# Second mixer's input projection by Strassen's seven products in 15 of its 16 blocks

## The chip, the cores and the metric
One core of one Trainium2 chip. The metric is device time in microseconds of one execution, the median of several runs. All data are float32; matmuls run on float32 split into a high part (rounded to float32r) and a low part (what the rounding left).

## The reference, cut to what matters
```python
# D_MODEL=1024, SEQ=512, DEC_BATCH=8 (so T = 520 columns), D_SC=2048
def short_conv_mixer(h, buf, w_in, conv_w, w_out):     # layer 1
    proj = h @ w_in                                    # (520,1024) @ (1024,8192)
    bg, cg, xin, z = four slices of 2048 columns of proj
    conv, new_buf = causal_dwconv(cg * xin, buf, conv_w)   # 3 taps
    y = bg * conv * jax.nn.silu(z)
    return y @ w_out, new_buf                          # (520,2048) @ (2048,1024)
# reference(): layer 0 is an SSD mixer, layer 1 this one, each
# x + mixer(rmsnorm(x)); a final rmsnorm. All caches are outputs too.
```
The change concerns `proj = h @ w_in` of this mixer and what follows it up to `y`.

## The kernel before
Channels lie on the 128 partitions, the 520 positions (512 of the prompt, 8 samples) in the free dimension, in two halves of TH = 260. `hhi` and `hlo` hold the high and low part of the normalised input as 8 tiles (k) of 128 channels. The row scale r1 of the RMSNorm of layer 1 isn't in them yet: it is multiplied in after the projection (r1 into z, r2 = r1*r1 into cg).

The second mixer runs 16 blocks, one for each 128 of its 2048 channels. A block has four parts in the order z, cg, xin, bg. A part (`project`, L1807, matmul L1817) is 8 k x 3 passes (whi*hhi, whi*hlo, wlo*hhi) x 2 halves = 48 matmuls of 128x128 weights on 260 columns, into a pair of PSUM banks of its own. The second mixer begins when the first one's output parts run out; the first block waits tile by tile for `hhi` and `hlo`, and ahead of its fourth part TensorE sums squares (L2109) in banks 6 and 7, which ScalarE must have read (`logs`, L512) before that part begins.

Weights: SyncE loads 128x1024 into one of two `raw` slots (L305) when the high and low part of the chunk two earlier are made; ScalarE copies it to `whi` (`high`, L527); VectorE subtracts to get `wlo` (`low`, L1064). There are four slots of `whi` and `wlo`.

VectorE's block (L1646 on) evacuates PSUM with products by r1, r2 and u, weighs the silu (L1666), applies three taps (L1674, L1679), and multiplies into a y tile (L1683 to L1692). ScalarE's block makes the four high parts and the silu (L1025). GpSimd has no work in this mixer. In the first mixer it makes products and sums of SBUF tiles (L435, L442, L463) beside VectorE.

Each engine has one queue, in the program's order. The first mixer's order is written out by hand; in the second, TensorE, VectorE and ScalarE run their blocks in hardware loops (`Fori`) and meet at semaphores. After the blocks TensorE turns the convolution's tails and runs the output projection (L2081), 16 chunks of 48 matmuls, with the y tiles split as the weights are.

Of the kernel before, what the change touches and what calls it, by code (L numbers as in the profile page):

```python
# [47 lines left out]
RAW, SLOT = 2, 4  # L48
# [34 lines left out]
OUT1 = IN1 + 4 * TILES  # L83
# [3 lines left out]
def hybrid_step(nc, ins, outs):  # L87
    x_prompt, x_sample = ins["x_prompt"], ins["x_sample"]

    with ExitStack() as ctx:  # L90
# [21 lines left out]
        raw = sb("raw", [P, RAW, 1024])  # L112
# [7 lines left out]
        thx = sb("thx", [P, T])  # L120
        xs = sb("xs", [P, 2, T])
# [3 lines left out]
        abc = sb("abc", [P, 2, SEQ])  # L125
        em = sb("em", [P, 2, SEQ])
# [29 lines left out]
        eps = sb("eps", [P, 2])  # L156

# [70 lines left out]
        row_t, row_c, par_t, par_c = sem("row_t"), sem("row_c"), sem("par_t"), sem("par_c")  # L228
# [30 lines left out]
        u_done, cg_free, xin_free, z_free, bg_free = (sem(n) for n in ("u_done", "cg_free", "xin_free", "z_free", "bg_free"))  # L259
        cs1_done, tail1_done, tap1, sl_done, slr_done, c2_done = (sem(n) for n in ("cs1_done", "tail1_done", "tap1", "sl_done", "slr_done", "c2_done"))  # L260
        wf_done, fin_tr, fin_ev, col_sq, col_rms, y_st = (sem(n) for n in ("wf_done", "fin_tr", "fin_ev", "col_sq", "col_rms", "y_st"))
        direct_st = sem("direct_st")

# [11 lines left out]

        def y_slot(r):
# [3 lines left out]
        def y_slot_free(eng, r):  # L280
            if r >= TILES:
# [5 lines left out]
            if r >= 4:  # L287
# [7 lines left out]
        def _(sp):  # L295
# [28 lines left out]
            def load_out(base, w):  # L324
                with sp.Fori(0, 2) as half:
                    for c in range(8):
                        load(half * 8 + (base + c), c, w[:, 2 * c:2 * c + 2, ds(sp.snap(half * 512), 512)])

            with sp.Fori(0, TILES) as j:
                for m, part in enumerate((3, 1, 2, 0)):  # L330
                    load(j * 4 + (IN1 + m), m, w_in1[:, :, ds(sp.snap(j * P + part * DI), P)])
            load_out(OUT1, w_out1)


# [158 lines left out]

        @block.scalar
        def _(act):
# [88 lines left out]
            def copy_cache():  # L584
                act.wait_ge(par_t, 1)
                for i in range(2):
# [3 lines left out]
                    if i == 0:  # L590
                        act.activation(colB[:, :], bank[4][:, 288:368], ACT.Copy).then_inc(par_c, 1)
# [379 lines left out]
            def out_phase(base):  # L971
# [31 lines left out]
            act.wait_ge(stat_mm, GROUPS + 1)  # L1003
# [1172 lines left out]
```

## Time and profile before
| | us |
|---|---|
| runs: median (lowest to highest) of 3 | 912.42 (909.78 to 912.77) |
| profiled execution: span, first to last instruction | 906.4 |
| TensorE busy | 881.7 |
| VectorE busy | 608.0 |
| ScalarE busy | 403.6 |
| GpSimd busy | 147.1 |
| second mixer, first part to last matmul of the blocks | 428.7 to 799.9 |
| output projection of the second mixer | 800.9 to 893.1 |

The durations below come from the one profiled execution, whose own time is known by its span alone. The 6.0 us between span and median lie outside the instructions. A busy TensorE doesn't mean that it runs at its peak; the chain of waits tells which work the end hangs on. In a row of the timeline an operation's duration holds what it waits for after it is started, not only its work.

### The profile page before, as it was taken

What the parts mean: (1) busy time and instruction counts of PE and PEld (TensorE: products, weight loads), DVE (VectorE), ACT (ScalarE), POOL (GpSimd) and SP (SyncE); (2) the same over time, 40 slices, a digit from 0 to 9 for tenths busy, and PEclk for the clock granted to TensorE, in tenths of its full rate; (3) what the DMA queues carried; (4) which work ended last, traced back from release to release, by engine and by line L of the source; (5) the groups of instructions that cost most, each with busy time, mean ns of one, the idle gap of its engine ahead of it and who ended that gap; (6) DMA issues with size and microseconds to landing.
All of it is one profiled execution on the core that took longest, in us unless ns stands there. A gap on an engine that the chain in (4) does not pass through costs nothing.

```text
span 906.4 us, 19336 instructions
## 1 busy us (share of the span) xinstructions
PE 881.7 (97%) x7385; PEld 870.2 (96%) x7385; DVE 608.0 (67%) x1039; ACT 403.6 (45%) x757; POOL 147.1 (16%) x95
## 2 busy tenths in 40 slices
PE   5999999999999999999999999999999999999996
PEld 5899999999999999989999999999999999999996
DVE  4579999969996999977575444544454555564533
ACT  6568677546855587643522222222211122253334
POOL 5404621433133404630000000000000000000000
PEclk9999999999999999999999999999999999999999
DMA  7336537644655366513343333333333333222212
GB/s 174 108 103 213 169 94 217 186 121 123 209 145 170 115 172 201 166 33 117 97 140 93 93 93 93 93 93 93 93 93 93 91 87 86 91 86 94 93 44 95
DMA packets 162993, 108.00 MB, mean 119 GB/s; under 512 B 5000, under 2 KB 155152, under 8 KB 162368
## 3 DMA queue, kind: packets, MB, share of 16 engines
q1 hardware_dynamic: 123876, 76.15, 28.7%
q10 hardware_dynamic: 38756, 30.61, 11.0%
q0 software_dynamic: 304, 0.48, 0.3%
q8 instruction: 35, 0.57, 0.3%
q14 instruction: 22, 0.18, 0.1%
HBM read 95.35 MB, written 12.14 MB: 119 GB/s over the span
## 4 chain that ended last, share of the span: by engine, by line
PE 76%; DVE 7%; issue 2%; ACT 2%; DMA 1%; DVEq 0%; POOLq 0%; POOL 0%; ACTq 0%
PE pair L1817 34%; PE bank L1817 20%; PE pair L1877 8%; PE pair L2081 5%; PE bank L2081 5%; DVE acc L1194 1%; PE bank L1970 1%; PE bank L1955 1%; PE bank L1719 1%; PE bank L1987 1%; DVE ybuf L1224 1%; DVE wlo L1064 1%; ACT em L711 1%; DMA abc<-a_rows 1%; DMA sample<-in_state_ssm 0%
## 5 line engine op out<-in xcount | busy, mean ns | idle before, releaser
L527 ACT ACTIVATE whi<-raw 128x1024 fp32r<-128x1024 f32 x136 | 143.7, 1057 | 353.9 <-PE bank L1817 137.3
L1817 PE MATMUL pair<-hhi,whi 128*128 128x260 f32 x1136 | 231.7, 285 | 0.2 <-DVE acc L1194 0.2
L1817 PE MATMUL pair<-hhi,wlo 128*128 128x260 f32 x1136 | 229.2, 283 | 0.0
L1817 PE MATMUL pair<-hlo,whi 128*128 128x260 f32 x1136 | 228.7, 283 | 0.0
L1064 DVE TENSOR_TENSOR wlo<-raw,whi 128x1024 fp32r<-128x1024 f32 x132 | 162.2, 1232 | 24.2 <-ACT whi L527 21.8
L1817 PEld LDWEIGHTS pair<-hhi,whi 128*128 128x128 f32 x1136 | 175.5, 189 | 1.9 <-DVE acc L1194 1.0
L1817 PEld LDWEIGHTS pair<-hlo,whi 128*128 128x128 f32 x1136 | 175.6, 189 | 0.0
L1817 PEld LDWEIGHTS pair<-hhi,wlo 128*128 128x128 f32 x1136 | 175.4, 189 | 0.0
L1817 PE MATMUL bank<-hhi,whi 128*128 128x260 f32 x512 | 103.1, 282 | 0.9 <-ACT sqs L512 0.9
L1817 PE MATMUL bank<-hhi,wlo 128*128 128x260 f32 x512 | 103.2, 283 | 0.0
L1817 PE MATMUL bank<-hlo,whi 128*128 128x260 f32 x512 | 103.0, 283 | 0.0
L1817 PEld LDWEIGHTS bank<-hhi,whi 128*128 128x128 f32 x512 | 78.9, 188 | 1.3 <-ACT sqs L512 1.3
L1817 PEld LDWEIGHTS bank<-hhi,wlo 128*128 128x128 f32 x512 | 78.9, 188 | 0.0
L1817 PEld LDWEIGHTS bank<-hlo,whi 128*128 128x128 f32 x512 | 78.7, 188 | 0.0
L442 POOL TENSOR_TENSOR sample<-sample 128x1024 f32<-128x1024 f32 x16 | 48.9, 3058 | 86.0 <-DVE sample L1362 86.0
L1194 DVE SCALAR_TENSOR_TENSOR acc<-pair,colA,acc 128x512 f32<-128x512 f32 (+1 forms) x72 | 54.1, 752 | 6.7 <-ACT acc L654 5.0
L1877 PE MATMUL pair<-yhi,whi 128*128 128x260 f32 x256 | 53.7, 291 | 2.2 <-DVE ylo L1233 2.0
L1877 PE MATMUL pair<-yhi,wlo 128*128 128x260 f32 x256 | 52.1, 285 | 0.0
L1877 PE MATMUL pair<-ylo,whi 128*128 128x260 f32 x256 | 51.9, 284 | 0.0
L1877 PEld LDWEIGHTS pair<-yhi,whi 128*128 128x128 f32 x256 | 40.0, 192 | 3.2 <-issue 3.1
L711 ACT ACTIVATE em<-abc,acol 128x128 f32<-128x128 f32 x128 | 39.2, 390 | 3.1 <-DMA abc<-a_rows 3.1
L783 ACT ACTIVATE sample<-sample,dcch 128x128 f32<-128x128 f32 x128 | 39.2, 390 | 2.8 <-issue 1.8
(256 smaller groups left out, 1306.7 us busy)
## 6 DMA issues: line engine op xcount, KB each, us to landing
raw<-in_sc_w_in SPq DMA_DIRECT2D x64, 512.0 KB, 4.0
raw<-in_ssd_w_in SPq DMA_DIRECT2D x40, 512.0 KB, 4.1
abc<-a_rows ACTq DMA_DIRECT2D x16, 512.0 KB, 4.2
sample<-in_state_ssm ACTq DMA_DIRECT2D x16, 512.0 KB, 4.4
out_new_ssm_s<-sample ACTq DMA_DIRECT2D x16, 512.0 KB, 4.9
raw<-in_ssd_w_out SPq DMA_DIRECT2D x16, 512.0 KB, 3.8
raw<-in_sc_w_out SPq DMA_DIRECT2D x16, 512.0 KB, 3.5
sample<-bc_rows ACTq DMA_DIRECT2D x4, 1024.0 KB, 6.2
```

Source lines behind the costliest of these rows:

```text
L442: pool.tensor_tensor(tdec, st[:, q % 2, :].rearrange("p (b n) -> p b n", n=NS), bcbc[:, :, 1, :], ALU.mult).then_inc(t2_done, 1)
L527: act.activation(whi[:, slot, :], raw[:, slot % RAW, :], ACT.Copy).then_inc(hi_done, 1)
L711: e = act.activation(em[:, h, c * Q:(c + 1) * Q], abc[:, h, c * Q:(c + 1) * Q], ACT.Relu, scale=-1.0, bias=acol[:, c, 2 * i + h:2 * i + h ...
L783: d = act.activation(s, s, ACT.Copy, scale=dcf[:, i * NB + b:i * NB + b + 1])
L1064: dve.tensor_tensor(wlo[:, slot, :], raw[:, slot % RAW, :], whi[:, slot, :].bitcast(F32), ALU.subtract).then_inc(lo_done, 1)
L1194: t = dve.scalar_tensor_tensor(acc[:, 0:n], pair[p][:, COL0 - PRE0 + k:COL0 - PRE0 + k + n], cw0(k, tile), acc[:, 0:n], ALU.mult, ALU.add)
L1224: dve.scalar_tensor_tensor(y, y, colB[:, w:w + 1], sqs[:, g, :], ALU.mult, ALU.mult).then_inc(ys_done, 1)
L1719: return pe.matmul(dst, src, ident[0:n, 0:n], is_transpose=True, start=True, stop=True)
L1817: mm = pe.matmul(b, w[:, slot, k * P:(k + 1) * P], h[:, k, cols], start=(k == 0 and i == 0), stop=(k == KT - 1 and i == 2))
L1877: mm = pe.matmul(half(p, hb), w[:, slot, k * 256 + part * P:k * 256 + (part + 1) * P], y[:, k, hb * TH:(hb + 1) * TH], start=(k == 0 and i ...
L1955: mm = pe.matmul(bank[5][:, c * P:(c + 1) * P], Bs[:, c, :], xdd[:, c, :], start=True, stop=True)
L2081: mm = pe.matmul(bank[2 * i + hb][:, 0:TH], w[:, c % SLOT, kk * 512 + i * P:kk * 512 + (i + 1) * P], y[:, hb * TH:(hb + 1) * TH], start=(c ...
```

## The change
Blocks 1 to 15 take their four row tiles as two pairs (`ROWS`): z with cg for an even pair, bg with xin for an odd one. A pair is a product of weights (2 row tiles x 2 halves of k) by h (2 halves of k x 2 halves of positions), made by Strassen's scheme in Winograd's form: 7 products of 4 k tiles, 84 matmuls of 260 columns in place of 96. Block 0 stays as it was (`first_block`).

- The weight blocks' sums S1 to S4 are made by GpSimd, 4 additions of 128x512 per pair. ScalarE makes the high parts: A (1024 wide, used by two products), A22 and the four sums (512 wide). VectorE makes the low parts of A, S2, S4 and A22; GpSimd those of S1 and S3.
- The sums of h (T1 to T4, 128x1040) are made once: ScalarE writes h32 in full precision (8 copies), GpSimd makes the four mixes, ScalarE and VectorE split them into `fhi`, `flo` and part of `hhi`, `hlo`.
- Partial sums that are needed twice are copied out of PSUM by ScalarE (`snapshot`, 4 per pair), so TensorE can go on accumulating in the bank; VectorE adds them to what stands in PSUM (`corner11`, `corner12`) or to each other (`corner22`).
- Two raw slots become four, loaded per pair; loops over blocks are unrolled on all engines. In the output projection the tails are turned between tiles of the first chunks.

```diff
+PAIRS = 2 * (TILES - 1)
+ROWS = (3, 1), (0, 2)
@@ sync: load of a pair
+            def load_pair(p):
+                if p == 1:
+                    sp.wait_ge(hi_done, IN1 + 4 + SLOT)
+                    ...
+                elif p > 1:
+                    pair_used(p - 2)
+                for row in (1, 0):
+                    slot = raw_of(p, row)
+                    col = ROWS[p % 2][row] * DI + (p // 2 + 1) * P
+                    sp.dma_start(raw[:, slot, :]..., w_in1[:, :, col:col + P]).then_inc(raw_in[slot], 16)
+            def pair_used(p):
+                sp.wait_ge(form_hi, 6 * (p + 1))
+                sp.wait_ge(form_lo, 4 * (p + 1))
+                sp.wait_ge(sum_done, 4 * (p + 1))
@@ gpsimd
+            def add(p, f, x, y):
+                pool.tensor_tensor(sums[f], x, y, ALU.add).then_inc(sum_done, 1)
+            def form_low(p, f):
+                pool.wait_ge(form_hi, 6 * p + HIGH[f])
+                pool.tensor_tensor(form_of(wlo, f), sums[f], form_of(whi, f).bitcast(F32), ALU.subtract).then_inc(form_lo_p, 1)
+            sum_1(0); sum_3(0); sum_2(0)          # on one line here
+            pool.wait_ge(h32_done, KT)
+            pool.tensor_tensor(T3, B22, B12, ALU.subtract).then_inc(mix_done, 1)
+            pool.tensor_tensor(T2, T3, B11, ALU.add).then_inc(mix_done, 1)
+            pool.tensor_tensor(T1, B11, B12, ALU.subtract).then_inc(mix_done, 1)
+            sum_4(0)
+            pool.tensor_tensor(T4, T2, B21, ALU.subtract).then_inc(mix_done, 1)
+            for p in range(PAIRS):
+                form_low(p, "S1")
+                if p + 1 < PAIRS:
+                    sum_1(p + 1)
+                form_low(p, "S3")
+                if p + 1 < PAIRS:
+                    sum_3(p + 1)
+                    sum_2(p + 1)
+                    sum_4(p + 1)
@@ scalar
+            for b in range(2):
+                act.wait_ge(st_st[b], 16 * 9)
+            for k in range(KT):
+                act.activation(h32[:, k, :], xT[:, k, :], ACT.Copy, scale=colB[:, n1 + k:n1 + k + 1]).then_inc(h32_done, 1)
+            form_high(0, "A"); form_high(0, "S2"); form_high(0, "S1")
+            act.wait_ge(stat_mm, GROUPS + 1)
             logs(parts, D)
             roots(parts, rs_done, GROUPS + 1)
             load_table(SILU)
+            mix_high(0); mix_high(1); mix_high(2)
+            form_high(0, "S3"); silu_z1(0); form_high(0, "S4"); form_high(0, "A22"); mix_high(3)
+            for p in range(PAIRS):
+                snapshot(p, "s")
+                if p % 2:
+                    silu_z1(p // 2 + 1)
+                form_high(p + 1, "A")
+                snapshot(p, "t")
+                form_high(p + 1, "S2")
+                snapshot(p, "y")
+                form_high(p + 1, "S1")
+                snapshot(p, "u")
+                form_high(p + 1, "S3"); form_high(p + 1, "S4"); form_high(p + 1, "A22")
+                ...
@@ vector
+            def block1(j):
+                p = 2 * j - 2
+                corner11(p, zr[:, 0:TH])
+                next_low1(p + 1, "A"); next_low1(p + 1, "S2")
+                corner22(p, u[:, TH:T])
+                dve.tensor_tensor(u[:, TH:T], u[:, TH:T], r2[:, TH:T], ALU.mult)
+                corner12(p, zr[:, TH:T])
+                dve.tensor_tensor(zr, zr, r1, ALU.mult).then_inc(zr_done, 1)
+                next_low1(p + 1, "S4")
+                dve.tensor_tensor(u[:, 0:TH], bank[3 * (p % 2)][:, 0:TH], r2[:, 0:TH], ALU.mult).then_inc(c21_done, 1)
+                cache_row(j)
+                next_low1(p + 1, "A22")
+                p += 1
+                corner11(p, bg[:, 0:TH])
+                weigh_silu(j)
+                next_low1(p + 1, "A"); next_low1(p + 1, "S2")
+                corner22(p, xin2)
+                dve.tensor_tensor(row[:, PRE1 + TH:PRE1 + SEQ], xin2[:, 0:SEQ - TH], u[:, TH:SEQ], ALU.mult)
+                dve.tensor_tensor(dec[:, :, PRE1], xin2[:, SEQ - TH:TH], u[:, SEQ:T], ALU.mult)
+                corner12(p, bg[:, TH:T])
+                next_low1(p + 1, "S4")
+            def end_block(j):                     # p = 2 * j - 1
+                dve.tensor_tensor(row[:, PRE1:PRE1 + TH], bank[3 * (p % 2)][:, 0:TH], u[:, 0:TH], ALU.mult).then_inc(c21_done, 1)
+                next_low1(p + 1, "A22")
+                conv1(j)                          # the three taps and c2, as before
+                dve.tensor_tensor(y_tile1(j), bg[:, :], c2, ALU.mult).then_inc(bg_free, 1)
@@ tensor
+            def product(p, f, part, which, hi, lo, first):
+                pe.wait_ge(form_hi, 6 * p + HIGH[f])
+                pe.wait_ge(form_lo_p ..., 2 * p + LOW_P[f])   # S1, S3; form_lo for the others
+                for k in range(4):
+                    cols = slice(part + k * P, part + (k + 1) * P)
+                    for i, (w, h) in enumerate(((whi, hi), (whi, lo), (wlo, hi))):
+                        mm = pe.matmul(bank[3 * (p % 2) + which][:, 0:TH], form_of(w, f)[:, cols], h[:, k, :], ...)
+                mm.then_inc(product_done, 1)
+            # pair_products(p): A, A (second half), S2, S1, S3, S4, A22, with
+            # snap_done ahead of S2 (s), S3 (t), S4 (y) and A22 (u)
```

## Rows read from the trace of the kernel before

**Rows 1.** The page's head and part 1: busy us, share, instructions.
```profile
span 906.4 us, 19336 instructions
PE 881.7 (97%) x7385; PEld 870.2 (96%) x7385; DVE 608.0 (67%) x1039; ACT 403.6 (45%) x757; POOL 147.1 (16%) x95
```
**Rows 2.** Chain of waits, 395 to 500 us: start, us, what, matmuls.
```profile
477.16 11.53 PE pair L1817 x96
```
**Rows 3.** Windows: stretch, length, busy (count) per engine, clock, DMA share, GB/s.
```profile
523.07:780.00 256.93, 256.93 (x2141) 256.93 (x2141) 130.49 (x246) 53.61 (x56) 0.00 (x0) 1.00 0.31 92
```
**Rows 4.** Groups by form, 480 to 830 us: busy, mean ns, idle before.
```profile
L1064 DVE TENSOR_TENSOR wlo<-raw,whi 128x1024 fp32r<-128x1024 f32 x60 | 73.4, 1224 | 13.6 <-ACT whi L527 12.1
...
L1679 DVE SCALAR_TENSOR_TENSOR acc<-ext,colB,acc 128x536 f32<-128x536 f32 x28 | 21.8, 777 | 1.8
L1666 DVE TENSOR_TENSOR thx<-th,sqs 128x520 f32<-128x520 f32 x14 | 9.7, 693 | 0.0
...
L1025 ACT ACTIVATE th<-zh 128x520 f32<-128x520 f32 x14 | 8.8, 627 | 0.0
L1674 DVE TENSOR_SCALAR acc<-ext,colB 128x536 f32<-128x536 f32 x14 | 7.0, 499 | 1.8
...
L978 ACT ACTIVATE em<-bank 80x256 f32<-80x256 f32 x1 | 0.4, 364 | 0.0
```
**Rows 5.** Timeline, VectorE and GpSimd, 103 to 110 and 343 to 348 us: start, duration.
```profile
104.48 2.41 POOL L442 TENSOR_TENSOR sample<-sample 128x1024 f32<-128x1024 f32 x1 [2.90 <-DVE sample L1362]
104.77 3.20 DVE L1288 TENSOR_TENSOR em<-em,turned 128x1024 f32<-128x1024 f32 x1 [0.36 <-ACT em L719]
106.85 2.29 POOL L463 TENSOR_TENSOR sqs<-sqs,sqb 128x520 f32<-128x520 f32 x1
...
343.40 1.22 DVE L1064 TENSOR_TENSOR wlo<-raw,whi 128x1024 fp32r<-128x1024 f32 x1
343.97 2.41 POOL L435 TENSOR_TENSOR sample<-sample,dtx 128x1024 f32<-128x1024 f32 x1 [2.17 <-DMA sample<-bc_rows]
344.54 2.92 DVE L1288 TENSOR_TENSOR em<-em,turned 128x1024 f32<-128x1024 f32 x1
```
**Rows 6.** The same view, 85 to 88 us.
```profile
85.28 1.90 POOL L435 TENSOR_TENSOR sample<-sample,dtx 128x1024 f32<-128x1024 f32 x1 [0.36 <-issue]
85.92 1.29 DVE L1322 TENSOR_SCALAR ybuf<-xs,dch 128x8 f32<-128x8 f32 x1
```
**Rows 7.** The same view, 118.7 to 120.5 us.
```profile
119.00 0.55 DVE L1334 TENSOR_TENSOR yob<-bank,turned 128x384 f32<-128x384 f32 x1
119.07 1.32 POOL L463 TENSOR_TENSOR sqs<-sqs,sqb 128x520 f32<-128x520 f32 x1
```
**Rows 8.** Timeline, ScalarE and TensorE, 442 to 449 us.
```profile
442.17 0.39 ACTq L791 DMA_DIRECT2D out_new_ssm_s<-sample  x1
...
447.20 0.85 ACT L512 ACTIVATE sqs<-bank,eps 128x260 f32<-128x260 f32 x2 [4.42 <-PE bank L2109]
...
448.10 0.50 PE L1817 MATMUL bank<-hhi,whi 128*128 128x260 f32 x2 [0.94 <-ACT sqs L512]
```
**Rows 9.** DMA issues, 425 to 470 us: count, KB each, us to landing.
```profile
raw<-in_sc_w_in SPq DMA_DIRECT2D x9, 512.0 KB, 4.1
```
**Rows 10.** Timeline of ScalarE, 430 to 432 us.
```profile
430.70 0.73 ACT L809 ACTIVATE hhi<-xT,colB 128x520 fp32r<-128x520 f32 x1 [2.03 <-DVEq L1252]
431.33 0.62 ACT L818 ACTIVATE sqb<-xT 128x520 f32<-128x520 f32 x1
```
**Rows 11.** Timeline of TensorE, 799 to 801 us.
```profile
800.90 0.50 PE L2081 MATMUL pair<-yhi,whi 128*128 128x260 f32 x2 [0.59 <-DVE ylo L1644]
```
**Rows 12.** Window 20 to 25 us, and the timeline of TensorE there.
```profile
20.00:25.00 5.00, 5.00 (x34) 5.00 (x34) 3.14 (x6) 3.39 (x7) 3.39 (x3) 0.75 0.39 105
...
19.13 0.63 PE L1800 MATMUL pair<-hlo,whi 128*128 128x260 f32 x2
19.56 0.64 PE L1800 MATMUL pair<-hhi,whi 128*128 128x260 f32 x2
```

More of the change, by code:

```diff
@@ L322, in _ @@
                     load(n, n, w_in0[:, :, col:col + P])
[L324 to L332, printed above, removed]
+            for m, part in enumerate(ROWS[0] + (2, 0)):
+                load(IN1 + m, IN1 + m, w_in1[:, :, part * DI:part * DI + P])
@@ L1695, in _, with form_low @@
-            with dve.Fori(0, STEPS) as J:
-                block1(J, 0)
-            for b in range(2):
-                dve.wait_ge(st_st[b], 16 * 9)
-            with dve.Fori(0, STEPS - 1) as J:
-                block1(J, 1)
-            block1(STEPS - 1, 1, 4)
+            def form_low(p, f):
+                dve.wait_ge(form_hi, 6 * p + HIGH[f])
+                src = sums[f] if f in SUM else raw[:, raw_of(p, 0), :] if f == "A" else raw[:, raw_of(p, 1), 512:1024]
+                dve.tensor_tensor(form_of(wlo, f), src, form_of(whi, f).bitcast(F32), ALU.subtract).then_inc(form_lo, 1)
@@ L2093, in part, with first_block @@
+            def first_block():
+                for m in range(4):
+                    if m < 2:
                         pe.wait_ge(res_add, ADDED[GROUPS, "o3", m] + 1)
[L2094 removed]
+                    elif m == 2:
                         pe.wait_ge(xd_done, TILES)
                         pe.wait_ge(tail_c, 1)
[L2097 to L2099 removed]
@@ L2100, in block1 @@
-                pe.wait_ge(cg_free, j + 1)
-                part(1)
-                pe.wait_ge(xin_free, j + 1)
-                part(2)
-                if first:
-                    pe.wait_ge(xsum_done, 7)
-                    pe.wait_ge(ln_done, GROUPS)
-                    for half in range(2):
-                        mm = pe.matmul(bank[6 + half][:, 0:TH], ones[:, :], sqs[:, 0, half * TH:(half + 1) * TH], start=True, stop=True)
-                    mm.then_inc(stat_mm, 1)
-                    pe.wait_ge(ln_done, GROUPS + 1)
@@ L2112, in block1 @@
-                pe.wait_ge(bg_free, j + 1)
-                part(3)
-            block1(0, first=True)
-            with pe.Fori(1, TILES) as j:
-                block1(j)
-            pe.wait_ge(tail1_done, TILES)
-            pe.wait_ge(xin_free, TILES + 1)
-            tf1 = tail1[:, :, :].rearrange("p r t -> p (r t)")
-            for i in range(2):
-                mm = transpose(bank[5][0:80, i * P:(i + 1) * P], tf1[:, i * 80:(i + 1) * 80])
-            mm.then_inc(tail_t, 1)
-            out_phase(OUT1)
+                    else:
+                        pe.wait_ge(xsum_done, 7)
+                        pe.wait_ge(ln_done, GROUPS)
+                        for half in range(2):
+                            mm = pe.matmul(bank[6 + half][:, 0:TH], ones[:, :], sqs[:, 0, half * TH:(half + 1) * TH], start=True, stop=True)
+                        mm.then_inc(stat_mm, 1)
+                        pe.wait_ge(ln_done, GROUPS + 1)
@@ L2128, in back @@
+            first_block()
+            for p in range(PAIRS):
+                pair_products(p)
+            out_phase()
             def back(t, hb):
```

503 lines of the change are left out of this document (389 added, 114 removed).

## The prediction
> **What bounds the kernel now.** I began with the page's totals: TensorE is busy for 97% of a span of 906.4 us [rows 1]. The chain of waits then shows that almost all of the chain's TensorE share is the line of the projections, and that in the second mixer it goes through nothing else: 96 matmuls take 11.53 us [rows 2], in each of the pieces of that length. That is 0.1201 us for each, at the full granted clock, and in the stretch from 523 to 780 us VectorE is busy for 130 of 257 us, ScalarE for 54 and GpSimd for 0 [rows 3]. So the stage of 16 blocks is bound by TensorE, and fewer matmuls pay only as long as the other three engines can feed it. The median of the runs, 912.42, is 6.0 us over the profiled span; I add those 6.0 at the end.
>
> **What TensorE gains.** One block is 4 x 48 = 192 matmuls; 15 blocks become two pairs each. A pair is 7 products x 4 k x 3 passes = 84 matmuls of the same 260 columns, where it was 96. 12 x 0.1201 = 1.44 us less in each of 30 pairs, 43.2 in all: a block takes 20.2 us of TensorE instead of 23.07 (346.0 for 15 blocks). More waits in front of a product cost nothing: the first block already waits twice per 6 matmuls and keeps its pace. Unrolling costs nothing either: the first mixer is unrolled and keeps 0.12.
>
> **ScalarE per pair.** One copy of 1024 (1.06), five of 512 (at most 0.62, by the silu of 520), four PSUM copies of 260 (0.36, by a copy of 256) and half a silu [rows 4]: 5.9 us of 10.1. Not a bound, but its order is: each snapshot stands behind a `form_high`, and that behind GpSimd's sum.
>
> **VectorE and GpSimd share something.** This decides the case. In the first mixer GpSimd and VectorE run side by side, so I looked at single instructions that overlap. At 104.77 VectorE starts a product of two SBUF tensors that takes 3.20 us; its like takes 1.22. GpSimd was in its own operation until 106.89, and 106.85 + 1.1 is 107.97, where the 3.20 ends. GpSimd's next addition, queued at 106.85, takes 2.29 instead of 1.31: it waited for VectorE until 107.97. At 343.97 GpSimd comes 0.65 us before VectorE's `wlo` ends and takes 2.41 instead of 1.90, and VectorE's next takes 2.92 [rows 5]. A tensor_scalar of 8 elements takes 1.29 us and ends with GpSimd's operation [rows 6]. Operations with one operand in PSUM aren't touched: 0.55 beside GpSimd's 1.32 [rows 7]. I went through every overlap from 40 to 400 us: none of two SBUF operands runs beside a GpSimd operation. So these operations exclude each other, whole instruction by whole instruction, and take turns when both have work.
> The Trainium skill says the same (SBUF — State Buffer, section "SBUF: two separate sides"): the port pair that both use is an exclusive lock, held for the whole instruction, by a VectorE operation with two SBUF inputs or in a 2-port mode against a GpSimd operation that reads SBUF. By this rule the change is slower; without it it would be the fast rival below; the rows agree with it (3.20 against 1.22).
>
> **The port's account for one new block (two pairs).** GpSimd: per pair 4 additions and 2 low parts of 512. An addition of 520 takes 1.31 undisturbed [rows 7], and 1.17 from handover to end (109.14 - 107.97) [rows 5]; for 512 I take 1.15 as floor and 1.29 as ceiling. 12 x 1.15 = 13.8 us (15.5).
> VectorE, with durations less about 0.12 that lies outside the hold (1.22 against 1.1): 2 low parts of 1024 at 1.10 = 2.2; 6 low parts of 512 at 0.56 = 3.4; zr, weighted silu, c2 and y, of 512 to 520, at 0.57 = 2.3; 4 of 260 with both operands in SBUF (two corners 22, u, row) at 0.30 = 1.2; two taps at 0.66 = 1.3; the first tap (tensor_scalar) 0.38; seven small ones 0.4 [rows 4]. Sum 11.1. What reads PSUM (corners 11 and 12, two products from PSUM: 6 x 0.34 = 2.0) needs no port.
> Port: 13.8 + 11.1 = 24.9 us per block, more than the 20.2 of TensorE and more than the 23.07 of today. That is the floor even if the port never stands idle. Before, GpSimd used it for nothing here.
>
> **A real block.** It can't be packed: when VectorE asks, it waits for up to a GpSimd operation. VectorE's own starts sum to 14.1 us (the above at start-to-start times, some 0.06 longer each, with the 2.0). With GpSimd's 12 in turn at 1.2 that is 28.5, less the 2.0 that run beside them: 26.5. I also walked one block, taking turns. Places where neither wants the port remain: GpSimd's next sum needs a new `raw`, whose load waits for VectorE's `A22` low part and lands 4.1 us later (row 1; the trace has 4.1 for such a load [rows 9]) or some 6 (row 0); and GpSimd's low part of S1 waits for ScalarE. Together some 1.3. That is 27.8 us per block; TensorE then stands about 7 us before the odd pair's first product, for `form_lo` of A, which VectorE makes only after the end of the block (conv, y). 15 x 27.8 = 417.0, +71.0 over 346.0. I take 27.8; the ends are 24.9 and 31 (another 2 us of idle port, and the clock, below).
>
> **The entry.** ScalarE's new work stands ahead of `logs`, and TensorE's fourth part waits for those. Today `logs` start at 447.20 and TensorE resumes at 448.10 [rows 8]. Now: the last store of a state is issued at 442.17 and lands about 4.1 us later, as other transfers of 512 KB do [rows 8, 9], then 8 copies into h32 at 0.63 (430.70 to 431.33) [rows 10], one high part 1.0 and two of 0.55 (starts of 0.96 and 0.55 apart), then logs 0.85: 446.3 + 5.0 + 2.1 + 0.85 = 454.3. +6.2. Then GpSimd does four mixes of 1040 (2.4 each), which need h32, and only then sums and low parts; VectorE's mix lows, conv and the rest (some 12 us) want the same port. ScalarE's snapshots of pair 0 stand behind `mix_high(3)`, that behind the fourth mix. Pair 0 ends 5.8 us late with no port in the way and some 13 with it; against a steady block of 27.8 I take +7.
> The SP queue isn't a bound: pair 0 loads into fresh slots right behind part 3, pair 1 waits for the first block's highs as before.
>
> **The exit.** The transposes of the tails no longer stand ahead of the output projection, where TensorE stands idle for 0.6 us now [rows 11]: -0.6. The last pair makes no sums (-4.7 of port) but 1024-wide low parts and four y low parts (+3.9): even. The 16 output chunks stay at TensorE's pace.
>
> **Sum.** 906.4 + 71.0 + 6.2 + 7.0 - 0.6 = 990.0; with 6.0: 996 us.
>
> **Rivals.**
> A, the port nearly packed. For it: both queues mostly have work, and the holds are as measured. Against it: orders are fixed, and each `raw` is asked for late. At 25.3 per block: +33.5, entry +10.2, exit -0.6: 955 us.
> B, TensorE's clock falls as well. After a pause the granted clock was 0.75 in the stretch 20 to 25 us, and two matmuls came each 0.43 us (0.215 for one, 1.2 GHz) instead of 0.24 [rows 12]. If the pause of 7 us brings that in each block, some 16 matmuls cost 0.095 more, 1.5 us, plus what follows late in the port: 29.7 per block, +99.5, entry +13.2: 1024 us. Against it: part of it is covered, since the port works on meanwhile.
> C, faster: no exclusion of weight in this stage, because GpSimd's work falls where VectorE waits for TensorE. Then the pair stage runs at TensorE's 10.1 us. VectorE's 14.1 and GpSimd's 15.5 both fit under 20.2 singly. 906.4 - 43.2 + 6.2 + 5.8 - 0.6 = 874.6, with 6.0: 881 us. It decides as soon as less than 20.2 us per block of both together want the port; the account says 24.9, and that sum leaves out nothing that could shrink by 4.7. Only if the exclusion were not general (another tile, another type) could it come; the `wlo` form itself is among the blocked ones [rows 5].
> That the change doesn't do what it says: the count of matmuls falls by 360 in any case.
>
> **Chances.** Forecast (970 to 1010) 0.52; A 0.22; B 0.17; C 0.07; between C and A 0.02. C is the whole of faster; within 0.3% 0.01 (about what a measurement of this kernel can tell from no change); slower 0.92. The range is from just below A's middle to above B: 945 to 1040.
>
> **What would show it.** Right: GpSimd busy about 30 x 6 operations, many well over 1.29 us; VectorE low parts of 512 with a mean over 0.9 instead of 0.6; a block of 26 to 30 us; TensorE idle before each odd pair with VectorE's `wlo` as releaser; TensorE's fourth part of the first block at about 454; output projection at 0.12 per matmul. Wrong: a block near 20.2 us, or low parts at 0.6 beside GpSimd; a stall of TensorE with ScalarE's snapshots or a DMA behind it would say that the order and not the port decides.

## The result, and the profile after

The changed kernel takes 986.23 us (median of 4 runs, 985.75 to 986.78), the kernel before 911.60 beside it (909.78 to 912.77): a ratio of 1.083, 95% interval 1.081 to 1.085. 996 was predicted, with a range of 945 to 1040. The profiled execution spans 985.0 us against 906.4 [rows 1], 78.6 more. (The medians lie 74.6 apart. In every execution that has both numbers the time is 1.7 to 1.9 us over the span, so of the 6.0 between 906.4 and 912.42 some 4 mean only that the profiled execution of the kernel before was a short one.)

The page's head, part 1 and the chain's first line; after them the window that answers to [rows 3]:

```profile
span 985.0 us, 19060 instructions
PE 879.4 (89%) x7025; PEld 862.6 (88%) x7025; DVE 820.9 (83%) x1163; ACT 512.9 (52%) x1009; POOL 419.7 (43%) x279
...
PE 50%; DVE 24%; issue 9%; ACT 4%; POOL 3%; DMA 1%; ACTq 0%; DVEq 0%; POOLq 0%
```
```profile
527.00:850.00 323.00, 268.63 (x1984) 266.04 (x1983) 300.51 (x355) 136.33 (x249) 202.31 (x143) 0.88 0.29 79
```

The 360 matmuls fewer are there, and yet TensorE is busy for as long as before (879.4 against 881.7): the granted clock is 0.88 in the pair stage, where it was 1.00. VectorE is busy for 300.5 of 323 us; it was for half of the time. A quarter of the chain is VectorE's.

Groups of VectorE and GpSimd by form, 500 to 860 us, which answer to [rows 4 and 7] (busy, mean ns, idle before):

```profile
L1866 DVE TENSOR_TENSOR wlo<-raw,whi 128x1024 fp32r<-128x1024 f32 x26 | 41.4, 1593 | 0.0
L1913 DVE SCALAR_TENSOR_TENSOR acc<-ext,colB,acc 128x536 f32<-128x536 f32 x28 | 34.9, 1245 | 0.5
L1866 DVE TENSOR_TENSOR wlo<-sqb,whi 128x512 fp32r<-128x512 f32 x26 | 30.5, 1173 | 0.2
L1907 DVE TENSOR_SCALAR acc<-ext,colB 128x536 f32<-128x536 f32 x14 | 21.5, 1537 | 0.0
...
L1917 DVE TENSOR_TENSOR thx<-thx,acc 128x8 f32<-128x8 f32 x13 | 15.1, 1161 | 0.0
...
L1966 DVE TENSOR_TENSOR ext<-pair,zh 128x260 f32<-128x260 f32 x13 | 5.4, 416 | 0.0
```
```profile
L579 POOL TENSOR_TENSOR em<-em,raw 128x512 f32<-128x512 f32 x27 | 41.0, 1520 | 21.9 <-DVE wlo L1866 21.9
...
L619 POOL TENSOR_TENSOR wlo<-em,whi 128x512 fp32r<-128x512 f32 x27 | 37.1, 1375 | 59.2 <-ACT whi L1161 59.1
```

The first tap, 499 ns before, takes 1537, though it reads only one tensor; the product of 8 columns takes 1161. The product that reads PSUM (L1966) takes 416 and isn't touched. All six of GpSimd's forms are above the 1.29 us of an undisturbed one, in the mean.

One handover from block to block, VectorE, then GpSimd, then TensorE, on one clock:

```profile
642.13 1.25 DVE L1917 TENSOR_TENSOR thx<-thx,acc 128x8 f32<-128x8 f32 x1
643.41 1.72 DVE L1972 TENSOR_TENSOR ybuf<-bg,thx 128x520 f32<-128x520 f32 x1
645.05 0.41 DVE L1950 TENSOR_TENSOR zh<-pair,sqs 128x260 f32<-128x260 f32 x1
645.39 1.95 DVE L1866 TENSOR_TENSOR wlo<-raw,whi 128x1024 fp32r<-128x1024 f32 x1
```
```profile
641.89 1.46 POOL L579 TENSOR_TENSOR em<-raw 128x512 f32<-128x512 f32 x1 [0.98 <-DMA raw<-in_sc_w_in]
643.31 1.26 POOL L619 TENSOR_TENSOR wlo<-sample,whi 128x512 fp32r<-128x512 f32 x1
644.72 1.54 POOL L579 TENSOR_TENSOR sample<-raw 128x512 f32<-128x512 f32 x1
```
```profile
642.61 0.28 PE L2460 MATMUL pair<-hhi,wlo 128*128 128x260 f32 x1
647.48 0.56 PE L2460 MATMUL pair<-hhi,whi 128*128 128x260 f32 x1 [4.60 <-DVE wlo L1866]
647.83 0.42 PE L2460 MATMUL pair<-hlo,whi 128*128 128x260 f32 x1
648.05 0.42 PE L2460 MATMUL pair<-hhi,wlo 128*128 128x260 f32 x1
```

Read the ends: GpSimd's 641.89 ends at 643.35, and with it VectorE's 8 columns (643.38). GpSimd's next ends at 644.57; y, which waited behind it, ends at 645.13, 0.56 later: that is its own length. GpSimd's operation from 644.72 waited for y in turn and ends at 646.26, and VectorE's low part of A 1.08 later. Meanwhile TensorE stands idle for 4.60 us and comes back at 1.2 GHz: 0.217 us per matmul instead of 0.12, for 24 of them. All of these pauses together, 425 to 990 us (total, times, longest):

```profile
PE pair L2460 <- DVE wlo L1866: 63.4, 14, 5.7
```

The period of a block is read from the first product of each (corner 11 of an even pair: first and last start):

```profile
L1950 DVE TENSOR_TENSOR zh<-pair,sqs x15: 414/416/423, 483.6 to 865.2; 128x260 f32<-128x260 f32 x15
```

(865.2 - 483.6) / 14 = 27.26 us. Before it was 23.07. So 15 x 4.19 = 62.9 of the 78.6 are the blocks', and 15.7 are entry and exit. This counts 15 blocks as the prediction does; only 14 intervals lie between the two rows. The last of them takes 28.8 us, and VectorE makes four low parts of y in it for the output projection; the other 13 take 27.14 in the mean and run from 25.1 to 28.3.

### The profile page after: what moved, and what is told of

The parts are those of the page before. It is cut to its first block, busy times and chain, and to the rows that moved or that the text cites. A ratio compares the mean times of both kernels' runs of the same rounds, so it can differ in the third digit from the quotient of the medians.

```text
span 985.0 us, 19060 instructions
## 1 busy us (share of the span) xinstructions
PE 879.4 (89%) x7025; PEld 862.6 (88%) x7025; DVE 820.9 (83%) x1163; ACT 512.9 (52%) x1009; POOL 419.7 (43%) x279
## 3 DMA queue, kind: packets, MB, share of 16 engines
q1 hardware_dynamic: 123876, 76.15, 27.2%
## 4 chain that ended last, share of the span: by engine, by line
PE 50%; DVE 24%; issue 9%; ACT 4%; POOL 3%; DMA 1%; ACTq 0%; DVEq 0%; POOLq 0%
PE pair L2130 13%; PE pair L2460 10%; PE pair L2190 7%; PE bank L2460 6%; DVE wlo L1866 6%; PE pair L2401 5%; PE bank L2401 4%; DVE acc L1913 3%; DVE acc L1907 2%; DVE thx L1917 2%; DVE ext L2002 1%; DVE acc L1411 1%; PE bank L2283 1%; PE bank L2268 1%; PE bank L2032 1%
## 5 line engine op out<-in xcount | busy, mean ns | idle before, releaser
L2460 PE MATMUL pair<-hhi,whi 128*128 128x260 f32 x360 | 112.7, 313 | 72.9 <-DVE wlo L1866 63.4
L2130 PE MATMUL pair<-hhi,whi 128*128 128x260 f32 x656 | 135.2, 288 | 0.6 <-DVE acc L1411 0.6
L2460 PE MATMUL pair<-fhi,whi 128*128 128x260 f32 x300 | 85.6, 285 | 2.3 <-POOL wlo L619 1.7
L2460 PE MATMUL pair<-flo,whi 128*128 128x260 f32 x300 | 84.9, 283 | 0.0
L2460 PE MATMUL pair<-fhi,wlo 128*128 128x260 f32 x300 | 84.9, 283 | 0.0
L676 ACT ACTIVATE whi<-raw 128x1024 fp32r<-128x1024 f32 x60 | 63.1, 1053 | 41.2 <-DMA raw<-in_ssd_w_in 34.5
L1177 ACT ACTIVATE sqs<-pair 128x260 f32<-128x260 f32 x60 | 23.2, 387 | 117.0 <-PE pair L2460 117.0
L1161 ACT ACTIVATE whi<-raw 128x1024 fp32r<-128x1024 f32 (+1 forms) x60 | 50.7, 845 | 62.8 <-PE pair L2460 45.1
L1866 DVE TENSOR_TENSOR wlo<-raw,whi 128x1024 fp32r<-128x1024 f32 (+1 forms) x60 | 78.1, 1302 | 2.1
L1281 DVE TENSOR_TENSOR wlo<-raw,whi 128x1024 fp32r<-128x1024 f32 x56 | 69.2, 1243 | 5.8 <-ACT whi L676 5.2
L619 POOL TENSOR_TENSOR wlo<-em,whi 128x512 fp32r<-128x512 f32 x30 | 42.3, 1409 | 62.4 <-ACT whi L1161 62.2
```

The lines of the kernel that those rows point to most:

```text
L619: pool.tensor_tensor(form_of(wlo, f), sums[f], form_of(whi, f).bitcast(F32), ALU.subtract).then_inc(form_lo_p, 1)
L676: act.activation(whi[:, slot, :], raw[:, slot % RAW, :], ACT.Copy).then_inc(hi_done, 1)
L1161: act.activation(form_of(whi, f), src, ACT.Copy).then_inc(form_hi, 1)
L1177: act.activation(snap_in[what], bank[3 * (p % 2) + which][:, 0:TH], ACT.Copy).then_inc(snap_done, 1)
L1281: dve.tensor_tensor(wlo[:, slot, :], raw[:, slot % RAW, :], whi[:, slot, :].bitcast(F32), ALU.subtract).then_inc(lo_done, 1)
L1866: dve.tensor_tensor(form_of(wlo, f), src, form_of(whi, f).bitcast(F32), ALU.subtract).then_inc(form_lo, 1)
```

## The experiments

The period and the entry of each run are read in the same way: the period from that row (the mean of 14 intervals, with the last of them by itself beside it), the entry from TensorE's stop behind the first block's third part to pair 0's corner 11. TensorE's stop itself lies at 445.9 to 452.3 us in these profiled executions, though the first mixer is the same in all. Times are in us; the kernel before took 909.5 to 911.6 beside them.

| kernel | median | period | last interval | entry |
|---|---|---|---|---|
| changed kernel | 986.2 | 27.26 | 28.8 | 37.7 |
| e1_write_only | 894.9 | 20.59 | 28.6 | 35.7 |
| e9_one_input | 897.4 | 20.59 | 28.2 | 35.7 |
| e2_low_a_first | 981.1 | 26.28 | 26.5 | 37.4 |
| e5_lows_on_vector | 955.5 | 24.74 | 27.8 | 35.0 |
| e3_all_on_vector | 941.9 | 23.96 | 27.2 | 36.3 |
| e8_keep_busy | 978.2 | 26.56 | 27.8 | 38.7 |
| e7_logs_first | 988.4 | 27.04 | 28.0 | 40.4 |
| e11_mixes_on_vector | 981.9 | 26.84 | 29.0 | 32.8 |
| e6_vector_tuned | 910.4 | 22.10 | 28.5 | 29.2 |
| e12_roots_first | 897.1 | 21.44 | 28.0 | 25.2 |

In every row but e2's the last interval lies between 27.2 and 29.0 us, whatever the period is. In e1 the 12 intervals from the second on are 20.09 and the last is 28.56: VectorE waits 5.94 us in it for ScalarE's high parts of y,

```profile
771.19 2.53 DVE L1876 TENSOR_TENSOR ylo<-ybuf,yhi 128x520 fp32r<-128x520 f32 x4 [5.94 <-ACT yhi L1211]
```

and TensorE then stands idle for 5.4. So a fast version (e1, e9, e12) pays 7 to 8.5 us once, near its end, that its blocks don't show.

The theory: two engines that take turns at one resource set the block. Its rivals: GpSimd's latency, VectorE's order, TensorE's clock.

**e1_write_only: GpSimd keeps its places and its time, but reads nothing**

```diff
-                pool.tensor_tensor(sums[f], x, y, ALU.add).then_inc(sum_done, 1)
+                # three memsets of 512, 512 and 256 columns, each behind the one before
+                write_only(sums[f]).then_inc(sum_done, 1)
```


> GpSimd's six operations per pair stay in their places and keep their waits, but from pair 2's sums and pair 1's low parts on each is three memsets (512, 512 and 256 columns) of the same destination, so GpSimd only writes; the sums and the low parts of S1 and S3 are left out. Theory (the port is held against VectorE by GpSimd's reading operations): VectorE's low parts of 512 fall from 0.96 to 1.17 us back to 0.6, and a block from 27.34 us to 20.5 to 22: 15 x 5.3 to 6.8 less, 885 to 905 us. If GpSimd's writes alone hold the port too, VectorE's operations stay stretched and the block depends on how long the memsets are. Rival (GpSimd's own latency from a raw block to a sum sets the block): if the three memsets are about as long as an addition, nothing changes, about 985 us. Rival (the order in VectorE's queue, low part of A behind taps and y): little changes, 970 us or more.

Measured 894.9 (ratio 0.982, 0.979 to 0.986). By form, 500 to 830 us:

```profile
L588 POOL MEMSET wlo<- 128x512 f32 x108 | 57.0, 528 | 26.7 <-ACT whi L1176 23.6
...
L1881 DVE TENSOR_TENSOR wlo<-raw,whi 128x512 fp32r<-128x512 f32 x28 | 19.3, 690 | 3.3 <-ACT whi L1176 3.3
...
L1881 DVE TENSOR_TENSOR wlo<-sqb,whi 128x512 fp32r<-128x512 f32 x27 | 18.6, 688 | 3.1 <-ACT whi L1176 3.1
...
L1922 DVE TENSOR_SCALAR acc<-ext,colB 128x536 f32<-128x536 f32 x15 | 12.2, 816 | 0.0
```

GpSimd is nearly as busy as in the changed kernel (407.7 us against 419.7), and each of its operations takes about 1.5 us, so it comes no sooner; but VectorE's low parts are back at 0.69 from 1.17, and the intervals of 20.09 are TensorE's own pace (20.2). That rules out GpSimd's latency and VectorE's order: what costs the time is that GpSimd reads.

Writing isn't free of it altogether. The first tap (L1922, one tensor read) takes 0.82 us here and 0.49 in e3, where GpSimd does nothing beside it, and the two small copies behind it (0.16 in e3) end with a pair of memsets:

```profile
700.97 1.28 POOL L588 MEMSET sample<- 128x512 f32 x2
```
```profile
701.71 0.57 DVE L1923 COPY cst<-ext 128x2 f32<-128x2 f32 x1
701.77 0.52 DVE L1924 COPY cst<-ext 128x8 f32<-128x8 f32 x1
```

The ends are 702.25, 702.28 and 702.29. So the memsets leave VectorE's low parts alone, but not its operations on one tensor. Only the tap delays what stands behind it, by 0.35 us per block, and that costs nothing here.

**e9_one_input: copies instead of additions**

```diff
-                pool.tensor_tensor(sums[f], x, y, ALU.add).then_inc(sum_done, 1)
+                pool.tensor_copy(sums[f], y).then_inc(sum_done, 1)
```


> From pair 2's sums and pair 1's low parts on, each of GpSimd's operations is a copy of 512 columns, one SBUF tile to another: it reads one operand instead of two (the sums and the low parts of S1 and S3 are left out). It tells what of a GpSimd operation holds VectorE up. If any reading holds the port, for as long as the operation lasts: VectorE's low parts of 512 stay over 0.9 us, and the block shrinks only by how much shorter a copy is than an addition (1.15): 930 to 986 us. If only two operands read at once do it: low parts at 0.69, block at 20.1, about 893 us as in the write-only run.

Measured 897.4 (0.986, 0.983 to 0.989). Timelines of GpSimd and VectorE:

```profile
700.02 0.82 POOL L582 COPY em<-raw 128x512 f32<-128x512 f32 x1 [0.36 <-DMA raw<-in_sc_w_in]
...
702.27 1.08 POOL L582 COPY em<-raw 128x512 f32<-128x512 f32 x1
```
```profile
700.39 0.72 DVE L2007 TENSOR_TENSOR ext<-cst,zh 128x252 f32<-128x252 f32 x1
...
701.86 1.01 DVE L1872 TENSOR_TENSOR wlo<-sqb,whi 128x512 fp32r<-128x512 f32 x1
...
702.80 0.42 DVE L1972 TENSOR_TENSOR ext<-pair,zh 128x260 f32<-128x260 f32 x1
```

Neither line of the expectation held as a whole. One operand read excludes VectorE too: the 252 columns take 0.72 instead of 0.42, the low part 1.01 instead of 0.69, and GpSimd's copies behind it 1.08 instead of 0.62. But a copy holds for only 0.48 us from handover to end (702.87 to 703.35), less than half of an addition's 1.15, and for 0.62 with its start. Even 12 x 0.6 = 7.2 is, with VectorE's 11.1, 18.3 us per block, less than the 20.2 of TensorE: the same exclusion costs nothing in time. It is the sum that decides, as rival C of the prediction said.

**e2_low_a_first: VectorE's order**

```diff
@@ vector, conv1(j)
                 dve.wait_ge(tap1, j * 3 + 3)
+                if 0 < j < TILES - 1:
+                    corner11(2 * j, zr[:, 0:TH])
+                    next_low1(2 * j + 1, "A")
+                    next_low1(2 * j + 1, "S2")
                 dve.wait_ge(slr_done, j + 2)
```


> Only VectorE's order changes: for blocks 1 to 14 the next pair's corner11 and the low parts of A and S2 stand ahead of the convolution's last product and of y, instead of behind them. TensorE then gets the even pair's first forms some 2 to 4 us earlier. Theory (the port is the limit of a block): the sum of the holds is still 24.9 us per block, so the block goes from 27.34 to no less than 25: 950 to 986 us, and the pause of TensorE turns up before another product. Rival (VectorE's order is what makes TensorE wait): the block falls to 21 to 23, 890 to 920 us. Rival (the fall of TensorE's clock after its pause makes the block long): a shorter pause keeps the clock, 24 matmuls of each block come 0.095 us sooner, 2.3 us per block, 950 us, and the granted clock of 500 to 850 us is 1.00 instead of 0.88.

Measured 981.1, and the waits have moved (TensorE's, 425 to 990 us, then ScalarE's, 500 to 850 us: total, times, longest):

```profile
PE pair L2465 <- ACT sqs L1177: 50.5, 14, 4.1
...
PE pair L2465 <- DVE wlo L1866: 6.4, 8, 1.4
```
```profile
ACT th L1190 <- DVE zh L1992: 74.1, 13, 6.1
```

The wait for the low part of A, 63.4 us in 14 times in the changed kernel, is nearly gone, and 50.5 us of another stand in its place: z, which now stands behind the low parts and y on VectorE, comes late, ScalarE's silu waits for it, and behind the silu stands the snapshot that TensorE needs. The order that TensorE seemed to wait for is worth 1 us per block, 26.28 against 27.26. (Another order might do better; this one moved the silu's wait too.)

**e3_all_on_vector and e5_lows_on_vector: less on GpSimd, more on VectorE**

```diff
@@ gpsimd (e3 leaves it pair 1's sums and pair 0's low parts; e5 all sums)
-            for p in range(PAIRS):
-                form_low(p, "S1")
-                ...
@@ vector, in the pair's order
+                low_v(p + 1, "S1")
+                sum_v(p + 2, "S1")            # e3 alone, and S3, S2, S4
```


> VectorE makes the sums from pair 2 on and the low parts of S1 and S3 from pair 1 on; GpSimd has nothing from pair 1 on. Theory (exclusion): VectorE's own starts of 14.1 us per block plus 12 more of 512 columns at 0.6 = 21.3, a block of 21.5 to 22.5 instead of 27.34: 15 x 4.8 to 5.8 less, 900 to 914 us, though VectorE does 7.2 us more work per block. With no exclusion VectorE would be no better off for GpSimd's absence: its busy time in a block would rise by 7.2 us over the 25.4 of today, to 32 us or more: 1050 us. GpSimd's latency as the limit would also expect a gain, so this run doesn't tell that rival apart; the write-only run does.

> The point between: GpSimd keeps the four sums of a pair, VectorE makes the low parts of S1 and S3. Theory (exclusion, in turns): VectorE 14.1 + 4 x 0.62 = 16.6, GpSimd 8 x 1.2 = 9.6, less the 2.0 that run beside: 24.2, with idle port 24.5 to 25.5 per block: 943 to 958 us. Each operation taken from GpSimd is then worth about 0.6 us per block. Rival (GpSimd's latency): GpSimd's chain per pair falls by a third and the block meets TensorE's, 20.5 to 22: 885 to 905 us.

e5: 955.5 (1.049, 1.045 to 1.052), period 24.74, as expected. e3: 941.9 (1.034, 1.030 to 1.037), slower than expected by 28, though VectorE's work isn't stretched any more. Its waits, 500 to 800 us, and one row by form:

```profile
DVE em L1886 <- DMA raw<-in_sc_w_in: 15.9, 12, 2.1
```
```profile
L1886 DVE TENSOR_TENSOR sqb<-em,raw 128x512 f32<-128x512 f32 x27 | 18.7, 692 | 0.9
```

VectorE does 7 us more work per block than in the changed kernel and the block is 3.3 us shorter. That agrees with the exclusion and rules out that VectorE is slowed by its own work alone; GpSimd's latency would expect a gain as well, and e1 is the run that excludes it. The 21.3 us that I took for VectorE's work were a little too few (262.6 busy us in 12 blocks are 21.9), and 1.3 more go on waiting for a raw row that isn't there yet.

e5 is the second case in which the sum is above TensorE's pace: 8 x 1.15 + 11.1 + 4 x 0.56 = 22.5 us of holds, and the period is 24.74, 2.2 more; in the changed kernel it is 24.9 and 27.26, 2.4 more.

**e8_keep_busy: TensorE's clock**

```diff
@@ tensor, before the first product of odd pairs from 3 on
+                for _ in range(36):
+                    pe.matmul(bank[7][:, 0:TH], hhi[:, 0, 0:P], hlo[:, 0, 0:TH], start=True, stop=True)
```


> Before the first product of each odd-numbered pair from 3 on (where TensorE stands idle 4.5 us in the mean for VectorE's low part of A), TensorE makes 36 matmuls of 260 columns that nothing needs, in a PSUM bank that is free. At full clock they take 4.3 us. Theory (the port sets the block, the clock's fall after the pause is partly covered): the granted clock of 500 to 850 us rises from 0.88 to 0.97 or more, and the block gets shorter only by what of the 2.3 us of slow matmuls stood in VectorE's way, 0 to 1.7 of 27 us: 962 to 986 us. Rival (the fall of the clock is a full part of the block, as my rival B had it): 2.3 us per block less, 15 times, 951 us.

```profile
527.00:850.00 323.00, 303.90 (x2495) 299.26 (x2494) 317.80 (x368) 136.72 (x256) 231.52 (x148) 1.00 0.29 80
```

This is the window that answers to the one of the changed kernel: clock 1.00 instead of 0.88. The kernel takes 978.2 us, 8.0 less. Per block the slow matmuls cost 24 x 0.097 = 2.3 us of TensorE's time and about 0.7 of the kernel's: the rest is covered, since VectorE and GpSimd work on. Rival B's mechanism was there, its price a third of what it named. (The 0.7 is rough: e7 and e11, whose edits touch no block, lie 0.2 and 0.4 under the changed kernel too.)

**e10_before_plus: the same GpSimd work where there is room**

```diff
@@ gpsimd of the kernel before
+            for n in range(4 * TILES):
+                pool.wait_ge(proj_done, IN1 + n + 1)
+                # three subtractions of 128x512, one behind the other
```


> The kernel before, with 12 subtractions of 128x512 on GpSimd in each of the 16 blocks of the second mixer, three behind each part, that nothing needs. The holds per block are 12 x 1.15 = 13.8 us and VectorE's 4 x 1.10 + 0.57 x 2 + 1.3 + 0.38 + 0.4 = 7.6 us: 21.4, under TensorE's 23.07. Theory (exclusion whose price is the sum of holds against TensorE's pace): VectorE's low parts of 1024 rise from 1.22 to 1.7 us or more in the mean, and TensorE keeps 0.12 per matmul: 908 to 916 us. Rival (GpSimd's work beside VectorE's slows a kernel whatever the sum, by contention or through late low parts): 935 us or more.

Measured 914.5 (1.0042, 1.0016 to 1.0068). By form, 500 to 780 us, and TensorE's waits:

```profile
L1072 DVE TENSOR_TENSOR wlo<-raw,whi 128x1024 fp32r<-128x1024 f32 x49 | 62.0, 1265 | 6.5 <-ACT whi L535 4.9
...
L1674 DVE TENSOR_TENSOR thx<-th,sqs 128x520 f32<-128x520 f32 x12 | 18.5, 1539 | 0.0
```
```profile
PE pair L2089 <- DVE ylo L1652: 3.9, 1, 3.9
```

The collisions are there (the weighted silu takes 1.54 instead of the 0.69 of [rows 4]), but they met other forms than the low parts, which I had named, and the stage stays at TensorE's pace. The time lost, 3.8 us, is about the one wait at its end, 3.9 against 0.59 [rows 11]. So 12 GpSimd operations per block cost nothing in the blocks at 21.4 us of holds in a block of 23.07, and 7 us at 24.9 in one of 20.2.

**e7_logs_first and e11_mixes_on_vector: the entry**

```diff
@@ scalar, e7
-            act.wait_ge(stat_mm, GROUPS + 1) ... logs, roots, load_table    # behind h32 and three high parts
+            act.wait_ge(stat_mm, GROUPS + 1) ... logs, roots, load_table    # ahead of h32
@@ vector, e11 (and the same four taken from gpsimd)
+            dve.wait_ge(h32_done, KT)
+            dve.tensor_tensor(T3, B22, B12, ALU.subtract).then_inc(mix_done, 1)
+            ...                                          # T2, T1, T4
             dve.wait_ge(rs_done, GROUPS + 1)
```


> ScalarE makes the logs, the roots and the silu's table load ahead of the eight copies into h32 instead of behind them and three high parts; nothing else moves. By the term of my sum (+6.2 for TensorE's fourth part of the first block, additive to pair 0's +7) the kernel gets 6 us faster: 980. Theory now, after the trace: pair 0 and pair 1 hang on GpSimd's chain (h32, four mixes of 2.4 to 2.9 us, then low parts and sums), and the copies into h32 now come 2.9 us later; so the fourth part starts near 449, TensorE waits the longer before the products of pair 0 and 1, and the whole is 986 to 989.

> The changed kernel with one edit: the four mixes of h are made by VectorE, ahead of its wait for the roots, instead of by GpSimd. Theory (the entry hangs on GpSimd's chain h32, four mixes of 2.4 to 2.9 us, low parts and sums of pair 1; that is why logs first brought nothing): the mixes end at 460 instead of 468, and everything in GpSimd's queue up to pair 1 comes 8 us sooner; some of that is lost to the port: 4 to 8 us less than the changed kernel, 978 to 982 us, all of it before 500 us; the blocks of 27 us stay as they are. Rival (ScalarE's order or the states' store holds the entry): 986 us.

Starts of TensorE after a wait in the entry (the wait and what ended it in brackets), first of the changed kernel, then of e7:

```profile
454.54 0.80 PE L2130 MATMUL bank<-hhi,whi 128*128 128x260 f32 x2 [8.63 <-ACT sqs L661]
463.83 0.36 PE L2460 MATMUL pair<-hhi,whi 128*128 128x260 f32 x1 [1.54 <-DVE zh L1924]
471.60 0.36 PE L2460 MATMUL pair<-fhi,whi 128*128 128x260 f32 x1 [1.74 <-POOL wlo L619]
475.87 0.59 PE L2460 MATMUL pair<-hhi,whi 128*128 128x260 f32 x1 [2.61 <-ACT yob L1177]
483.82 0.56 PE L2460 MATMUL pair<-hhi,whi 128*128 128x260 f32 x1 [4.98 <-issue]
```
```profile
451.13 0.51 PE L2130 MATMUL bank<-hhi,whi 128*128 128x260 f32 x2 [2.74 <-ACT sqs L661]
466.00 0.56 PE L2460 MATMUL pair<-hhi,whi 128*128 128x260 f32 x1 [8.85 <-DVE zh L1927]
```

e7 takes 988.4 us, no less: the wait before the fourth part shrinks from 8.63 to 2.74, and 8.85 us stand before the next product. The two waits aren't a sum but one chain with two outlets. e11 takes 981.9, 4.3 less, and its entry is 4.9 shorter, though the expectation said that all of the gain would lie before 500 us: TensorE's stop came 5.9 us later in that run and its period was 0.42 shorter, and these two cancel. What makes the period 26.8 or 27.0 instead of 27.3 us with an edit that doesn't touch the blocks (e11, e7) stays open; single intervals of these traces, the last ones aside, vary more, from 24.9 to 28.7.

**e6_vector_tuned and e12_roots_first: a version without GpSimd but for pair 0's four sums**

```diff
@@ e6, to e3: first tap and tail copies on scalar for blocks 1 to 15; mixes, low
@@ parts of pair 0 and sums of pair 1 on vector; sums of pair p + 2 later in its order
+                act.activation(acc[:, 0:CONV1], row[:, 0:CONV1], ACT.Copy, scale=...).then_inc(tap1, 1)
@@ e12, to e6
+            form_high(0, "A"); form_high(0, "S2"); form_high(0, "S1")
+            logs(parts, D); roots(parts, rs_done, GROUPS + 1)
             # wait for the states' store, then the eight copies into h32
@@ vector, e12
-                dve.wait_ge(sum_done, 4 * p + SUM[f] - 1)
+                if f != "S3":
+                    dve.wait_ge(sum_done, 4 * p + {"S1": 0, "S2": 1, "S4": 3}[f])
```


> Everything the trace of e3_all_on_vector showed as removable is removed: VectorE makes the four mixes of h too (1.15 each at 1040 columns, in the 11 us in which it waits for the roots of layer 1) and the low parts and sums of pairs 0 and 1; ScalarE makes the first tap and the copies of the convolution's tail for blocks 1 to 15; the sums of pair p+2 stand later in VectorE's order, so that their raw rows have landed (1.3 us of waiting per block in e3). Theory: in a block VectorE has 23.7 - 1.3 - 0.6 = 21.8 us of work, 15 x 1.9 = 29 less than e3; the entry loses GpSimd's mixes (2.4 to 2.9 us each, one after the other), some 8 to 12 us less: 900 to 908 us, level with the kernel before or up to 1% faster. If the wait for roots and states and not the mixes holds the entry, 908 to 916.

> e6_vector_tuned with two edits. Entry: ScalarE makes pair 0's first three high parts, the logs and the roots in the 3.4 us in which it waits for the states' last store, and the eight copies into h32 behind them; VectorE evacuates the first block before it mixes h. Unlike in the logs-first run the mixes are not GpSimd's any more and start no later than before. Block: two waits of VectorE on its own last operation go (S2's sum waited for S3's, S3's sum for the row), 0.2 to 0.24 us each, some 0.6 per block. Theory: TensorE's fourth part starts near 451 instead of 459, pair 0's third product near 463 instead of 470, -7 us; the block 22.1 to 21.5, -8 us; together 895 us, 1.5% under the kernel before. If the entry hangs on the store of the states and the mixes, only 2 to 3 us of the 7 come: 900. If the 22.1 us per block are TensorE's waits for ScalarE's snapshots behind the first tap and not VectorE's work, the blocks stay: 903.

e6: 910.4 (1.0011, 0.9995 to 1.0026), no difference from the kernel before that can be told. Period 22.10 where 21.8 was expected, 21.61 without the last interval. e12: 897.1 (0.985, 0.982 to 0.987), 1.5% faster than the kernel before. The period falls by 0.66 (14 x 0.66 = 9.2 us), the entry by 4.0 instead of 7: pair 0's third product now waits 6.1 us for a snapshot behind ScalarE's mix highs (the longest wait in the first of these rows). VectorE stays the bound of a block: in 12 blocks of 20.9 us it is busy for 249.1 of 250.6 us. The window is wider:

```profile
PE pair L2506 <- ACT sqs L1161: 14.1, 14, 6.1
PE pair L2506 <- DVE wlo L1862: 7.2, 2, 5.4
```
```profile
500.00:800.00 300.00, 288.48 (x2371) 285.63 (x2370) 289.58 (x541) 174.58 (x338) 0.00 (x0) 0.99 0.37 103
```

## Why the prediction was right, and where its sizes were off

- **What bounds it, and the turns.** Right, and shown from both sides: take GpSimd's reads away and the block falls to 20.6 (e1), take its work over and it falls though VectorE does more (e3, e5). The turns can be read off the ends of the rows above.
- **A block of 27.8.** Measured 27.26: 62.9 us instead of 71.0. The account of 24.9 as a floor stood: no order got under it with all of GpSimd's operations in place (e2 26.28, e8 26.56). What the block takes beyond it, for places where the port is idle and for all that the account left out, is 2.4 us and not 2.9. Where TensorE stands, and for what, was right (14 times for the low part of A), the length was not: 4.5 us in the mean instead of 7. The other 2.3 us over the 20.2 are the 24 matmuls at the low clock (20.2 + 4.5 + 2.3 = 27.0), which I had left to rival B.
- **VectorE's own 14.1 us.** Too low by 0.5 to 1.2. In 12 blocks of 20.09 us e1 has it busy for 187.6, 15.6 per block, or 15.3 without the tap's wait; in e3 it is 21.9 per block, 7.3 of them the 12 operations taken over, which leaves 14.6. Of the 28 us by which e3 missed its expectation this explains some 0.5 us per block; the waits for the raw row, 1.3 per block, explain more.
- **The entry.** Predicted +6.2 for the fourth part and +7 for pair 0, exit -0.6: 12.6. Measured 15.7, or 17.0 if the first mixer's end is taken as equal (445.9 instead of 447.2). The fourth part began at 454.54, as predicted (454.3), but the wait before it grew by 7.7 us (8.63 against 0.94 [rows 8]), for the first mixer ended earlier. The working was wrong in kind: it added the two terms, and e7 shows that the first by itself is worth nothing; both hang on the chain h32, mixes, snapshots.
- **The exit.** Predicted as even but for -0.6. In the changed kernel the last interval is 1.5 us over the 27.3 before it; where the blocks are fast (e1, e9, e12) it is 7 to 8.5 over, and the prediction's fast rival had no term for that.
- **Rival B.** Its clock fall came at all 14 pauses, with 16 to 26 slow matmuls, mostly 24, instead of 16. Its price was about 8.0 us in all, not 28.
- **Rival A.** The order tried (e2) didn't reach its 25.3. **Rival C.** Its condition (holds under 20.2) was made in e1 and e9, and the blocks came as it said. The times are 895 and 897 and not 881: of the 18.8 us between e1's span of 893.4 and its 874.6, 8.5 are the last interval, 2.4 the later end of the first mixer, and the rest lies in the entry.
- **The sum.** Blocks 8.1 too much, entry and exit 3.1 too little, and the step from span to time 4.8 too much: 996 - 8.1 + 3.1 - 4.8 = 986.2. The 6.0 us of that step aren't time outside the instructions, as the text above the prediction has it; 1.2 were found between this span and its median, and 1.8 within one execution. That 996 came within 10 us is in part luck, since the terms miss in both directions.

## What to carry to other kernels

Before work is moved to GpSimd to relieve VectorE, add up per period how long each of the two holds what both need: VectorE's operations on two SBUF operands and its tensor_scalar and copies from SBUF to SBUF, and GpSimd's operations that read SBUF. Where the sum was under the period of the engine that bounds the kernel (18.3 of 20.2, 21.4 of 23.07) the work was free in the blocks, even where single operations doubled. Where it was over it (22.5, 24.9), the period came out 2.2 to 2.4 above the sum, and each of the four operations that e5 moved back to VectorE gave back 0.6 us: VectorE makes it in 0.6 us where GpSimd holds for 1.15. No run here lies between 21.4 of 23.07 and a sum over the period, so leave a margin. When a wait goes and the time doesn't, look for the next outlet of the same chain before adding its price to another's.

## What the runs showed of the hardware

- GpSimd's memsets (0.53 us for 512 columns) don't hold up VectorE's low parts, operations on two tensors (0.69 us), but do stretch those on one: the first tap took 0.82 us instead of 0.49, a copy of 2 columns 0.54 instead of 0.16 (e1, e3). A copy on GpSimd holds up both kinds, for some 0.5 us, an addition for 1.15.
- An instruction of 8 columns can cost 1.2 us: VectorE's small operations pay a full turn as the large ones do (1161 ns in the mean at L1917).
- After the 14 pauses for the low part of A (1.8 to 5.7 us, 4.5 in the mean) TensorE ran 16 to 26 matmuls at 1.2 GHz (clock 0.88 over the stage); with the pauses filled the clock was 1.00.
- The end of the first mixer, whose program is the same, moved by up to 6.4 us between the profiled executions (445.9 to 452.3). Executions of the kernel before alone lie as far apart (906.7 to 913.0), so it needn't be the kernels; why, no run here tells.
